# Closing products of the first block in three rounded passes, and the ends of layer 0's heads in another order

### What is the reference?

```python
for l in range(DEPTH):
    need_ctx = l < DEPTH - 1
    ...
    x_lat = x_lat + mod_l[2] * (mix_l @ w_out[l])
    x_lat = x_lat + mod_l[5] * conv_ffn(modulate(x_lat, norm_g[l, 1], mod_l[3], mod_l[4]),
                                        ffn_up[l], ffn_conv_w[l], ffn_conv_b[l], ffn_down[l])
    if need_ctx:
        x_ctx = x_ctx + mod_c[2] * (mix_c @ w_out[l])
        ...
```

### Which lines change?

Both layers' closing products are done with weights in rounded and rest parts and with the mixer output in the same two parts, in three passes. The output blocks of layer 0 are split by ScalarE, GpSimd and VectorE in the last head, those of layer 1 head by head from head 1 on. The first two output tiles are computed together, block by block of the mixer output. In layer 0's heads the copies of transposed probabilities, the squares of the head outputs, the context probabilities and the reciprocal of the gate come in another order, and the reciprocal is done in two halves. In layer 1 two modulation tiles (74, 75) move from the closing products into heads 2 and 3, which now have two each, as heads 0 and 1 have. The first feed-forward weight parts go to buffers of their own.

```diff
@@ -141,15 +141,18 @@
         tile(("even", i, 4), "even", 5 * i + 4, "product", "even", i, 4)
 
     UP_ADA = 20
-    ODD_ADA = [(68, 69), (70, 71), (72,), (73,)]
+    ODD_ADA = [(68, 69), (70, 71), (72, 73), (74, 75)]
+
+    def wout_rest(layer, b):
+        return "rest_pool" if b >= 2 and layer or b < 3 and not layer else "rest"
 
     def wout_tiles(layer):
         for b in range(KD):
             if layer == 0 and b in (0, 2):
                 ada_tiles(24 + b, 25 + b)
-            if layer and b < 6:
-                ada_tiles(74 + b)
-            tile(("wout", layer, b), f"wout{layer}", b, "product", "wout", layer, b)
+            if layer and b < 4:
+                ada_tiles(76 + b)
+            tile(("wout", layer, b), f"wout{layer}", b, wout_rest(layer, b), "wout", layer, b)
 
     def ffn_tiles(layer):
...
@@ -883,21 +884,29 @@
         sc.activation(ak, BANK[7], ACT.Copy, scale=AD ** -0.5).then_inc(*mark("ak_copied", i))
         sc.wait_ge(*at("product", "even", i, 3))
         sc.activation(av3[:, :, 0:128], v3(BANK[6], 128), ACT.Copy).then_inc(*mark("av_copied", i))
+        if i == AH - 1:
+            for b in range(2):
+                act_round(("wout", 0, b), pair(b), wout_free(0, b))
         act_exps(us)
         sc.wait_ge(*at("product", "even", i, 4))
         sc.activation(sg0, BANK[7], ACT.Exp, scale=-1.0).then_inc(*mark("output_gate", "even", i))
         for t in range(4):
+            if i == AH - 1 and t == 3:
+                for k in range(3):
+                    act_mix(0, k, at("mixed_heads", k))
             sc.wait_ge(*at("numerators", i, t))
             sc.activation(v3(dn[:, 4 * t:4 * t + 2], 1), v3(BANK[NUM[t]], 256)[:, :, 128:129],
                           ACT.Abs).then_inc(*mark("denominators", i, t))
 
-        def head_norm():
+        def head_squares():
             for t in range(4):
...
@@ -909,7 +918,18 @@
                 ins = sc.activation(h, h, ACT.Copy, scale=dn[:, 4 * t + 3:4 * t + 4])
             ins.then_inc(*mark("heads_normed", i))
 
-        weigh_copies(sc, 1, E, groups0(i), TB0, PT0, between=head_norm)
+        weigh_copies(sc, 1, E, groups0(i), TB0, PT0, only=(1,))
+        head_squares()
+        weigh_copies(sc, 1, E, groups0(i), TB0, PT0, only=(3,))
+        head_norm()
+        if i == AH - 1:
+            act_mix(0, 4, at("mixed_attention", 0))
+        weigh_copies(sc, 1, E, groups0(i), TB0, PT0, only=(5,))
+        if i == AH - 1:
+            for k in (5, 6, 7):
+                act_mix(0, k, at("mixed_attention", k - 4))
+            act_round(("wout", 0, 2), pair(2), wout_free(0, 2))
+            act_mix(0, 3, at("mixed_heads", 3))
 
     def dve_even(i):
         us, E = units0(i), ("even", i)
...
@@ -955,13 +975,15 @@
             ve.wait_ge(*at("forward_head", i, t))
             ve.scalar_tensor_tensor(h, b[:, 256:384], dn[:, 4 * t + 1:4 * t + 2], h, ALU.mult,
                                     ALU.add).then_inc(*mark("heads", i, t))
+        weigh_copies(ve, 0, E, groups0(i), TB0, PT0, only=(0, 2))
         dve_probs(us[1])
-        weigh_copies(ve, 0, E, groups0(i), TB0, PT0)
+        ve.tensor_scalar(sg0, sg0, 1.0, None, ALU.add).then_inc(*mark("sigmoid_sum", "even", i))
+        ve.wait_ge(*at("sigmoid_sum", "even", i))
+        ve.reciprocal(sg0[:, 0:CTX], sg0[:, 0:CTX])
+        weigh_copies(ve, 0, E, groups0(i), TB0, PT0, only=(4,))
+        ve.reciprocal(sg0[:, CTX:TOK], sg0[:, CTX:TOK]).then_inc(*mark("sigmoid", "even", i))
         ve.wait_ge(*weighed(E, groups0(i)))
         ve.tensor_copy(MIX[:, (4 + i) * TOK:(5 + i) * TOK], BANK[3]).then_inc(*mark("mixed_attention", i))
-        ve.tensor_scalar(sg0, sg0, 1.0, None, ALU.add).then_inc(*mark("sigmoid_sum", "even", i))
-        ve.wait_ge(*at("sigmoid_sum", "even", i))
-        ve.reciprocal(sg0, sg0).then_inc(*mark("sigmoid", "even", i))
         ve.wait_ge(*at("sigmoid", "even", i))
         ve.wait_ge(*at("heads_turned", i))
         ve.scalar_tensor_tensor(MIX[:, i * TOK:(i + 1) * TOK], BANK[5], v(V_HG + i), sg0, ALU.mult,
...
@@ -977,19 +999,65 @@
                 po.tensor_tensor(w, w, CT[:, C_TRI + 128 * dr:C_TRI + 128 * dr + 128],
                                  ALU.mult).then_inc(*mark("gap_triangle", i, dr, s))
         pool_rope(("even", i), at("normed", "even", i, 0), q0[:, CTX:TOK], ROPE1, t2)
+        if i == AH - 1:
+            for b in range(2):
+                pool_rest(("wout", 0, b), pair(b), wout_free(0, b))
+            for k in (0, 1, 2, 4, 5, 6):
+                mix_rest(po, 0, k)
 
 
 
     FIRST = 3
     acc_o, sq_o = SCR[:, 0:TOK], [SCR[:, TOK:2 * TOK], SCR[:, 2 * TOK:3 * TOK]]
 
+    def wout_free(layer, b):
+
+        if b >= PAIRS:
+            return [at("product", "wout", layer, b - PAIRS)]
+        return [at("product", "odd", 3, b + 1)] if layer else []
+
+    def mix_parts(layer, k):
+
+        if layer == 0:
+            return MIX_HI[:, k * TOK:(k + 1) * TOK], MIX_LO[:, k * TOK:(k + 1) * TOK]
+        return MIX_LO[:, k * TOK + SEQ:(k + 1) * TOK], MIX_LO[:, k * TOK:k * TOK + SEQ]
+
+    def mix_block(layer, k):
+        return MIX[:, k * TOK:k * TOK + (SEQ if layer else TOK)]
+
+    def act_mix(layer, k, event):
+        sc.wait_ge(*event)
+        sc.activation(mix_parts(layer, k)[0], mix_block(layer, k), ACT.Copy).then_inc(*mark("h_rounded", "mix", layer, k))
+
+    def mix_on_pool(layer, k):
+        return k % 4 < 3
+
+    def mix_rest(eng, layer, k):
+        hi, lo = mix_parts(layer, k)
+        eng.wait_ge(*at("h_rounded", "mix", layer, k))
+        ins = eng.tensor_tensor(lo, mix_block(layer, k), hi.bitcast(F32), ALU.subtract)
+        ins.then_inc(*mark("rest_pool" if mix_on_pool(layer, k) else "h_rest", "mix", layer, k))
+
     def pe_wout(layer):
         n = TOK if layer == 0 else SEQ
-        te.wait_ge(*(at("mixed_heads", AH - 1) if layer == 0 else at("mixed_near", 3)))
-        for b in range(KD):
+        for b in range(2):
+            te.wait_ge(*at(wout_rest(layer, b), "wout", layer, b))
+        order = (0, 1, 2, 4, 5, 6, 7, 3) if layer == 0 else range(KD)
+        for x, k in enumerate(order):
+            te.wait_ge(*at("rest_pool" if mix_on_pool(layer, k) else "h_rest", "mix", layer, k))
+            hi, lo = mix_parts(layer, k)
+            for b in range(2):
+                wh, wl = (v3(w, 128)[:, k, :] for w in pair(b))
+                te.matmul(BANK[b][:, 0:n], wh, hi, start=x == 0, stop=False)
+                te.matmul(BANK[b][:, 0:n], wh, lo, start=False, stop=False)
+                ins = te.matmul(BANK[b][:, 0:n], wl, hi, start=False, stop=x == KD - 1)
+                if x == KD - 1:
+                    ins.then_inc(*mark("product", "wout", layer, b))
+        for b in range(2, KD):
             if b >= 4:
                 te.wait_ge(*at("residual", layer, b - 4))
-            pe_product(("wout", layer, b), BANK[b % 4], n, mixk(n))
+            pe_product3(("wout", layer, b), pair(b % PAIRS), BANK[b % 4], n, lambda k: mix_parts(layer, k)[0],
+                        lambda k: mix_parts(layer, k)[1], wout_rest(layer, b))
         te.wait_ge(*at("square_sum", layer, KD - 2))
         te.matmul(BANK[4][:, 0:n], mean_d, acc_o[:, 0:n], start=True, stop=False)
         te.wait_ge(*at("x_squared", layer, KD - 1))
@@ -1002,6 +1070,8 @@
             if b >= 2:
                 sc.wait_ge(*at("square_sum", layer, b - 2))
             sc.activation(sq_o[b % 2][:, 0:n], xv[:, b, TOK - n:TOK], ACT.Square).then_inc(*mark("x_squared", layer, b))
+            if b + 3 < KD:
+                act_round(("wout", layer, b + 3), pair(b % PAIRS), wout_free(layer, b + 3))
             if b == 5:
                 for j in range(FIRST):
                     act_round(("up", layer, j), up_pair(j), up_free(layer, j))
@@ -1016,16 +1086,19 @@
                 ve.wait_ge(*at("square_sum", layer, b - 1))
             ve.tensor_tensor(acc, acc, sq_o[b % 2][:, 0:n], ALU.add).then_inc(*mark("square_sum", layer, b))
 
+        if layer == 0:
+            mix_rest(ve, 0, 7)
+            mix_rest(ve, 0, 3)
         ve.wait_ge(*at("wout_cleared", layer))
         for b in range(KD):
             if layer == 0 and b in (0, 2):
                 dve_ada(24 + b)
             if layer == 0 and b == 3:
                 dve_ada_bias(24, 4)
-            if layer and b < 6:
-                dve_ada(74 + b, 1)
-            if layer and b == 6:
-                dve_ada_bias(74, 6)
+            if layer and b < 4:
+                dve_ada(76 + b, 1)
+            if layer and b == 4:
+                dve_ada_bias(76, 4)
             ve.wait_ge(*at("product", "wout", layer, b))
             for s in ((0, 1) if layer == 0 else (1,)):
                 c = 256 * s if layer == 0 else 0
@@ -1035,6 +1108,8 @@
             ins.then_inc(*mark("residual", layer, b))
             if b:
                 add(b - 1)
+            if layer == 0 and b + 3 < KD:
+                dve_rest(("wout", layer, b + 3), pair(b % PAIRS), wout_free(layer, b + 3))
```

(53 more changed lines are left out.)

### What does the profiler show before the change?

How to read it: one execution, slowest core, us unless ns; L and a number is a source line. 1 busy time by engine, 2 the same in 40 slices (tenths; PEclk the granted TensorE clock), 3 DMA queues, 4 the chain that set the end, 5 groups by cost and what they waited for, 6 DMA issues and landing times.

```text
span 1713.5 us, 24182 instructions
## 1 busy us (share of the span) xinstructions
PE 1613.1 (94%) x9260; PEld 1306.6 (76%) x9260; DVE 1063.3 (62%) x1985; ACT 668.5 (39%) x1261; POOL 409.8 (24%) x345
## 2 busy tenths in 40 slices
PE   7999999889999999989888999989999999989888
PEld 5555565448888888866666999988888888779677
DVE  4567878458777788747767788555544555133821
ACT  1432433133333332344442555544444444134411
POOL 1012102001111110115430111026555554013401
PEclk9899999999999999999999999999999999999999
DMA  9323223223343466502325455544443333325131
GB/s 350 128 99 115 89 68 136 98 73 131 141 142 143 145 210 208 195 21 99 113 85 199 156 186 177 192 151 149 135 136 124 123 130 129 129 95 181 50 129 37
DMA packets 63827, 231.18 MB, mean 135 GB/s; under 512 B 7408, under 2 KB 8432, under 8 KB 63456
## 3 DMA queue, kind: packets, MB, share of 16 engines
q1 hardware_dynamic: 60800, 218.65, 37.4%
q0 software_dynamic: 2192, 6.29, 1.1%
q10 hardware_dynamic: 720, 4.68, 0.7%
HBM read 228.55 MB, written 1.05 MB: 134 GB/s over the span
## 4 chain that ended last, share of the span: by engine, by line
PE 88%; DVE 7%; ACT 3%; issue 2%; POOL 1%; DMA 0%; DVEq 0%; ACTq 0%; POOLq 0%
PE ps L240 15%; PE ps L258 11%; PE ps L260 11%; PE ps L259 11%; PE ps L1218 4%; PE ps L1219 3%; PE ps L1220 3%; PE ps L1845 3%; PE ps L725 2%; PE ps L248 2%; PE ps L715 2%; PE ps L618 2%; PE ps L387 2%; PE ps L302 1%; PE ps L1660 1%
## 5 line engine op out<-in xcount | busy, mean ns | idle before, releaser
L273 DVE TENSOR_TENSOR weights_rest<-ring,weights_rounded 128x1024 fp32r<-128x1024 f32 x181 | 246.0, 1362 | 63.6 <-ACT weights_rounded L267 63.5
L267 ACT ACTIVATE weights_rounded<-ring 128x1024 fp32r<-128x1024 f32 x207 | 216.6, 1053 | 96.1 <-PE ps L1220 94.1
L258 PE MATMUL ps<-h_hi,weights_rounded 128*128 128x512 f32 (+1 forms) x640 | 215.0, 336 | 0.0
L259 PE MATMUL ps<-h_lo,weights_rounded 128*128 128x512 f32 (+1 forms) x640 | 215.0, 336 | 0.0
L260 PE MATMUL ps<-h_hi,weights_rest 128*128 128x512 f32 (+1 forms) x640 | 215.0, 336 | 0.0
L1204 POOL TENSOR_TENSOR big<-scratch 128x512 f32<-128x512 f32 (+1 forms) x44 | 64.2, 1460 | 410.2 <-DVE scratch L1190 410.2
L1144 ACT ACTIVATE scratch<-ps,vectors 128x512 f32<-128x512 f32 (+1 forms) x88 | 59.2, 672 | 191.2 <-PE ps L260 182.1
L240 PE MATMUL ps<-h,ring 128*128 128x512 f32 x288 | 131.4, 613 | 2.2 <-DVE h L471 2.2
L240 PE MATMUL ps<-mix,ring 128*128 128x256 f32 (+1 forms) x448 | 126.4, 444 | 5.2 <-DVE mix L967 4.7
L259 PEld LDWEIGHTS ps<-h_lo,weights_rounded 128*128 128x128 f32 x640 | 121.5, 190 | 12.6
L258 PEld LDWEIGHTS ps<-h_hi,weights_rounded 128*128 128x128 f32 x640 | 121.5, 190 | 12.6
(11 more groups left out here) (324 smaller groups left out, 3636.5 us busy)
## 6 DMA issues: line engine op xcount, KB each, us to landing
ring<-in_up SPq DMA_DIRECT2D x88, 512.0 KB, 3.9
ring<-in_ada_rest SPq DMA_DIRECT2D x80, 512.0 KB, 4.4
ring<-in_a_in SPq DMA_DIRECT2D x80, 512.0 KB, 3.5
ring<-in_down SPq DMA_DIRECT2D x44, 512.0 KB, 3.5
ring<-in_even SPq DMA_DIRECT2D x20, 512.0 KB, 3.5
ring<-in_ada_first SPq DMA_DIRECT2D x16, 512.0 KB, 8.2
ring<-in_wout SPq DMA_DIRECT2D x16, 512.0 KB, 3.5
ring<-in_odd SPq DMA_DIRECT2D x16, 512.0 KB, 3.5
```

Source lines behind the costliest of these rows:

```text
L258: te.matmul(bank[:, 0:n], wh[:, k, :], hi(k), start=k == 0, stop=False)
L259: te.matmul(bank[:, 0:n], wh[:, k, :], lo(k), start=False, stop=False)
L267: sc.activation(pair[0], place(*key), ACT.Copy).then_inc(*mark("rounded", *key))
L273: ve.tensor_tensor(pair[1], place(*key), pair[0].bitcast(F32), ALU.subtract).then_inc(*mark("rest", *key))
```

### How long did it take before?

| | |
|---|---|
| time, median of 3 runs | 1713.38 us (1712.33 to 1714.7) |
| the profiled execution | 1714.8 us, span 1713.5 us |
| granted TensorE clock, mean | 0.982 of full |
| TensorE busy | 1613.1 us (94% of the span) |
| VectorE busy | 1063.3 us (62%) |
| ScalarE busy | 668.5 us (39%) |
| GpSimd busy | 409.8 us (24%) |
| chain that ended last | TensorE 88%, VectorE 7%, ScalarE 3% |

### Did it help?

The edit hardly moved the run time (-0.19%).

| | before | changed kernel |
|---|---|---|
| median | 1713.12 us (20 runs, 1711.85 to 1717.43) | 1710.53 us (20 runs, 1707.91 to 1711.04) |
| ratio to before | | 0.9981 (95% interval 0.9974 to 0.9988) |
| profiled execution / its span | 1714.8 / 1713.5 us | 1708.81 / 1707.5 us |

The change makes the kernel 2.6 us faster, not the 8.7 us that was forecast. The two profiled executions stand 6.0 us apart. Some of that is chance: the first head of layer 0 already ends 2.75 us earlier in the profile of after (134.47 against 137.22 us), and over all profiles of this study that point lies between 134.5 and 137.3 us. So the stages are compared by their own lengths.

What follows compares the result with a forecast made beforehand. TensorE was taken to bound both layers' closing products; -13.5 + 2 - 4.2 + 1.5 + 7 - 1.5 = -8.7 us, so 1713.4 becomes about 1705 us, 8 times in 10 between 1698 and 1711.

Steps and rivals of the forecast that it cites:

- Layer 0's products: Layer 0's closing products: 64 times three rounded passes take 43.4 us on TensorE, 13.5 us less than full precision.
- 2 us of stall for one weight tile: Layer 0's closing products: block 5's weight tile waits for VectorE, which has two modulation tiles first; 2 us lost.
- Layer 0's last head: Layer 0's last head: with the reciprocal moved up and finished blocks split early, closing products start 4.2 us earlier.
- the reciprocal ahead of the last copy: Layer 0's first three heads: half the reciprocal precedes the last VectorE copy, 0.5 us more each, 1.5 us.
- Layer 1's heads: Layer 1's heads 2 and 3: second modulation tile costs 2.75 us each, two weight rests about 1.5; 7 us more.
- 1.5 us for two weight rests: Layer 1's head 3: two weight rests it did not have before add about 1.5 us.
- Layer 1's closing products: Layer 1's closing products: cheaper passes save 4.9 us, of which GpSimd's late weight rests leave 1.5 us.
- cheaper passes: Layer 1's closing products: 192 rounded passes of 121 ns take 23.2 us instead of 28.1, 4.9 us less.
- waits on the rests of the weight tiles: Layer 1's closing products: five rests on GpSimd, each after residual, square and rounding, pace TensorE; 1.5 of 4.9 us remains.
- The strongest way to the other side: New roundings and splits lengthen all heads by 1.5 us (12 us), layer 1's products gain nothing: about 1718 us; slower 0.06.

### Why was the prediction right or wrong?

The direction was right and the size was not: 1705 us was forecast, 1710.53 us measured, 2.6 us less than before instead of 8.7. **The main cause is that layer 1's part of the change costs 15.4 us against 18.0 us that layer 0's part gains.** With layer 1's part undone the kernel took 1695.14 us, and its layer 1 stages had the lengths of before. The forecast's terms give 14.2 us less for layer 0 and 5.5 us more for layer 1, so both were too small. That layer 0 gained 3.8 us more than forecast hid part of the error in layer 1, and 1710.53 us lies within the forecast's 1698 to 1711 us only by this luck.

- **Layer 0's products, forecast 13.5 us less and 2 us of stall for one weight tile.** The size per pass was right (43.8 us for the products from 301.3 us, forecast 43.4). The stall did not come: TensorE had no wait between its passes. The rest of the weight tile for block 5, behind residual 2 and its rounding, was done at 327.7 us, about 0.9 us before its first pass.
- **Layer 0's last head, forecast 4.2 us less.** Right: from the start of head 3 to the first closing product it took 59.93 us before and 55.69 us after. Each of the middle heads got 0.35 us longer where the clock was full in both (55.22 to 55.57 us, head 1), for the reciprocal ahead of the last copy; 0.5 was forecast. In the two profiles heads 1 and 2 together still got 0.9 us shorter (112.03 to 111.15 us), because the kernel before ran the end of head 2 at a mean clock of 0.91.
- **Layer 1's heads, forecast 7 us more.** The mechanism held, the size was short: heads 2 and 3 took 8.5 us more. A second modulation tile on VectorE made each head longer: with tiles 74 and 75 put back the two heads were 5.8 us shorter (5.5 forecast). What the forecast had as 1.5 us for two weight rests was more: one new GpSimd rest ran into VectorE's scalings of head 3's probabilities and held one of them for 2.1 us, and TensorE waited 2.55 us and ran the head's end at a mean granted clock of 0.68, between its two levels of 1.2 and 2.4 GHz. With that one rest moved behind the scalings, TensorE's clock stayed at 1.00 there and the kernel took 1706.66 us, 3.9 us less. The clock did not fall every time: with the modulation tiles of the closing stage moved behind its residuals, the scaling was held and TensorE waited 2.55 us all the same, and the clock behind it was 1.00.
- **Layer 1's closing products, forecast 1.5 us less. This is the step that failed.** From head 3's transposes to the normalisation behind the products it took 6.7 us more: 1.0 us in the head's end, at the lower clock just named, 5.0 us in the products and 0.6 us behind them. The forecast took 4.9 us off for cheaper passes and gave 3.4 us back for waits on the rests of the weight tiles. Both terms were mis-sized. TensorE waited 6.0 us for rests. And the passes were not 4.9 us cheaper: TensorE was busy for 27.0 us against 27.9 us of full-precision products, because a pass took 145 ns on average in the part of the stage that has these waits, at a mean clock of 0.87, against 118 ns in the first 5.9 us, without a wait, at 1.00. The forecast had reckoned all 192 passes at full clock and put this at nothing. The sequence of residual, square, rounding and rest was seen rightly, as what paces TensorE; but no duration was worked out for one round of it against the 2.9 us that a block takes TensorE at full clock.

What sets that closing stage is not one thing. With the roundings moved out from behind the residuals the kernel took 1706.84 us, 3.7 us less, and the products 29.8 instead of 32.9 us: that order is a cause. With the five rests on VectorE instead of GpSimd it stayed at 1710.53 us: the stretching of VectorE's instructions by GpSimd's rests (3.40 us for one of 1.22) went, but VectorE's own rest and its wait for the rounding took its place. With the weight stream reordered, so that no weight tile waits for a ring place that a modulation tile holds, it took 1708.89 us (1.6 us less). With the modulation tiles moved behind the residuals in that order of the stream it took 1710.20 us, so their place ahead of the residuals is no cause that the runs show; in the old order the same move took 1720.27 us, because ScalarE waited 16.9 us for weight tiles whose ring places the modulation tiles held. With roundings ahead and the other stream it took 1710.21 us: TensorE waited 1.0 us for rests and 3.5 us for VectorE's residuals. In each of these kernels TensorE still waited 4.1 to 6.5 us between the passes, and its mean clock in them was 0.89 to 0.95. That VectorE's amount of work is the limit common to them is likely but not shown; how short the stage gets with all the limits lifted together stays open.

The strongest way to the other side had every head of both layers 1.5 us longer and layer 1's products gaining nothing, for 1718 us. The second half was nearer than the forecast, as these products lost 5.0 us. The first was not: layer 0's heads hardly changed, and the loss in the heads fell on layer 1's heads 2 and 3.

The Trainium skill, page "SBUF — State Buffer", section "Who interferes with whom", says that a VectorE instruction with two SBUF inputs contends with a GpSimd instruction that reads SBUF, and that one with at most one SBUF input outside the two-port modes does not. The traces agree: during GpSimd's rests the sums and modulation instructions with two SBUF inputs grew by 1.5 to 2.2 us, and the residual, which reads one of its two blocks from PSUM, kept its 0.48 us. The same section counts `tensor_scalar` among the operations that can use a two-port mode and then contend; the scaling that took 2569 ns during a rest, and 480 ns without it, is one; in which mode it ran no run shows.

### What carries over to other kernels?

Three rounded passes are cheaper on TensorE than one full-precision product (here 679 against 889 ns for 512 columns), but they move the weights' preparation onto the other engines: compare the time of a block on TensorE with the whole loop that prepares the next block, with each engine's program order and everything that stands ahead in it. Where a block was 5.5 us long the change gained, where it would have been 2.9 us long it lost. And a gain on TensorE that is worked out at full clock holds only where TensorE does not wait: with 6.0 us of waits the passes of layer 1 took 27.0 us instead of 23.2, and 0.9 us of the gain was left; in layer 0, with no wait between the passes, the clock was 1.00.

When tiles of two consumers share one ring, look at which tile stands one ring length ahead of each: a tile that is consumed late delays a load of the other stream. Before a helper engine gets a new piece of work, look at which instructions of its neighbour run at that time.

### What did the runs show of the hardware that was not expected?

- A GpSimd subtraction of 2.4 us lengthened the VectorE instructions with two SBUF inputs that met it by 1.5 to 2.2 us, and one scaling by 2.1 us. The delay usually reaches TensorE's clock: after a wait of 2.55 us for that scaling the granted clock was 0.68 in the next 5.3 us, and without the hold 1.00; the kernel got 3.9 us shorter. In one of eight profiles with the same hold and the same wait the clock stayed at 1.00.
- Four GpSimd rests one behind the other took 11.90 us (2.68, 3.40, 2.59 and 3.38), against 2.36 us for a single one that also held a VectorE instruction. Between them VectorE's instructions got through, one for each rest, at 2.21 to 3.42 us instead of 0.41 to 1.23. With both queues full, both engines were slower.
